# Local attention without its twenty products that nobody reads

## The edit

The helper `keep_swa` and its ten calls are left out: two products ahead of each of `values(4)` to `values(7)`, two on either side of the turning of the last block's heads, four behind the scores of groups 8 and 9, and two ahead of each of `values(8)` and `values(9)`. Twenty products in all, of 320 columns each. Every other instruction stays in its order.

```diff
-        def keep_swa(n):
-
-            for i in range(n):
-                mm(bank[3][:, 0:T], hT[:, 0, 0:P], hT[:, i, :], start=True, stop=True)
-
...
             probs(i)
             if i < 6:
                 scores(*GROUPS[i + 2])
-            keep_swa(2)
             values(i)
-        keep_swa(2)
         turn_heads(2, range(0, 5))
-        keep_swa(2)
         read(pe, ("qkT", 2, 4))
         scores(*GROUPS[8])
         scores(*GROUPS[9])
-        keep_swa(4)
         for i in (8, 9):
             probs(i)
-            keep_swa(2)
             values(i)
         read(pe, ("spv", 4, 1))
```

## The computation

```python
def swa_prompt(q, k, v, sinks):
    ...
    s = jnp.einsum('bnqhgd,bnkhd->bnhgqk', qc, kw).astype(F32) * (C_HDIM ** -0.5)
    s = jnp.where(valid[None, :, None, None, None, :], s, -jnp.inf)
    p = sink_softmax(s, sinks)
    o = jnp.einsum('bnhgqk,bnkhd->bnqhgd', p.astype(v.dtype), vw)
    return o.reshape(B, L, C_HEADS * C_HDIM)

# odd layer
mp = swa_prompt(qp, kp, vp, attn_sinks[j]) @ attn_w_out[j]
ms = swa_sample(qs, ks, vs, cache_swa_k[j], cache_swa_v[j], attn_sinks[j]) @ attn_w_out[j]
...
xp = xp + cross_attn(...)      # then the top-2-of-8 mixture of experts
```

## Where the time went without the edit

| | |
|---|---|
| time, median of 3 | 1569.37 us (1568.97 to 1571.93) |
| the profiled execution's own time | 1570.64 us |
| its span | 1568.9 us |
| TensorE busy | 1504.5 us (96%) |
| VectorE busy | 1071.3 us (68%) |
| ScalarE busy | 881.4 us (56%) |
| mean granted clock of TensorE | 0.986 |
| TensorE's share of the chain that ended last | 82% |

### Its profile

How to read it: one execution, slowest core, us unless ns; L and a number is a source line. 1 busy time by engine, 2 the same in 40 slices (tenths; PEclk the granted TensorE clock), 3 DMA queues, 4 the chain that set the end, 5 groups by cost and what they waited for, 6 DMA issues and landing times.

```text
span 1568.9 us, 22038 instructions
## 1 busy us (share of the span) xinstructions
PE 1504.5 (96%) x7900; PEld 1248.6 (80%) x7900; DVE 1071.3 (68%) x1031; ACT 881.4 (56%) x977; POOL 153.4 (10%) x160
## 2 busy tenths in 40 slices
PE   6998999899999999999899999999999999999995
PEld 6996657699999964578787888888888888888884
DVE  5667323555454416645568988989888898988984
ACT  4454113553333233434467777777777777777773
POOL 2012001120000011001143010100001010000100
PEclk9999999999999999999999999999999999999998
DMA  9432323255553479201099999999999999999992
GB/s 287 158 108 88 134 78 127 61 145 148 155 139 111 147 261 289 108 11 55 1 354 404 387 382 391 379 395 388 383 388 382 391 379 396 387 384 388 382 389 81
DMA packets 240976, 393.13 MB, mean 251 GB/s; under 512 B 11523, under 2 KB 110550, under 8 KB 240886
## 3 DMA queue, kind: packets, MB, share of 16 engines
q1 hardware_dynamic: 234214, 372.32, 66.4%
q0 software_dynamic: 6448, 19.73, 4.2%
q10 hardware_dynamic: 256, 0.34, 0.1%
HBM read 367.38 MB, written 26.28 MB: 251 GB/s over the span
## 4 chain that ended last, share of the span: by engine, by line
PE 82%; DVE 4%; ACT 2%; DMA 2%; issue 1%; SPq 0%; POOL 0%; DVEq 0%; POOLq 0%; ACTq 0%
PE bank L1462 27%; PE bank L1480 15%; PE bank L1235 10%; PE bank L957 5%; PE bank L1256 4%; PE bank L1063 4%; PE bank L1269 3%; PE bank L1466 3%; PE bank L942 2%; PE bank L933 2%; PE bank L1490 1%; DMA view<-in_moe_w 1%; PE bank L1169 1%; PE bank L1319 1%; PE bank L1326 1%
## 5 line engine op out<-in xcount | busy, mean ns | idle before, releaser
L2620 DVE TENSOR_TENSOR part<-view,part 128x2048 fp32r<-128x2048 f32 x264 | 604.0, 2291 | 80.4 <-ACT part L1955 78.9
L1955 ACT ACTIVATE part<-view 128x2048 fp32r<-128x2048 f32 x264 | 506.4, 1918 | 120.9 <-PE bank L1462 76.3
L1462 PE MATMUL bank<-part,xg 128*128 128x512 f32 x1920 | 452.4, 393 | 2.2 <-ACT view L1592 2.0
L1462 PEld LDWEIGHTS bank<-part,xg 128*128 128x128 f32 x1920 | 358.7, 188 | 77.9 <-issue 2.1
L1480 PE MATMUL bank<-part,hidT 128*128 128x512 f32 x1056 | 250.2, 391 | 0.0
L1480 PEld LDWEIGHTS bank<-part,hidT 128*128 128x128 f32 x1056 | 196.9, 188 | 40.6 <-DVE part L2620 0.2
L1235 PE MATMUL bank<-hT,ffn_w 128*128 128x320 f32 x1056 | 155.5, 309 | 2.6 <-DVE view L2098 2.6
L1235 PEld LDWEIGHTS bank<-hT,ffn_w 128*128 128x128 f32 x1056 | 155.0, 188 | 3.1 <-DVE view L2098 2.9
L957 PE MATMUL bank<-h,e_tile 128*128 128x320 f32 x576 | 88.3, 315 | 9.5 <-DVE e_tile L2065 9.5
L957 PEld LDWEIGHTS bank<-h,e_tile 128*128 128x128 f32 x576 | 86.6, 192 | 10.5 <-DVE e_tile L2065 10.4
L1256 PE MATMUL bank<-gT,ffn_w 128*128 128x320 f32 x528 | 77.6, 309 | 0.0
(11 more groups left out here) (313 smaller groups left out, 1593.5 us busy)
## 6 DMA issues: line engine op xcount, KB each, us to landing
view<-in_moe_w SPq DMA_DIRECT2D x528, 512.0 KB, 11.6
view<-in_ffn_w SPq DMA_DIRECT2D x44, 512.0 KB, 5.1
slots<-view SPq DMA_DIRECT2D x5, 2560.0 KB, 21.1
view<-in_even_w_in SPq DMA_DIRECT2D x6, 2048.0 KB, 11.5
view<-in_ffn_w SPq DMA_DIRECT2D x8, 1408.0 KB, 6.2
view<-in_attn_w_in SPq DMA_DIRECT2D x3, 2048.0 KB, 7.8
view<-in_xattn_w_k SPq DMA_DIRECT2D x2, 2048.0 KB, 9.9
view<-in_xattn_w_v SPq DMA_DIRECT2D x2, 2048.0 KB, 8.7
```

Source lines behind the costliest of these rows:

```text
L1462: ins = mm(H[g][w], xg[x][:, at], part[u % 3][r][:, (2 * c + w) * 512:(2 * c + w + 1) * 512], start=begin and n == 0, stop=done and n == 2)
L1955: A(part[u % 3][0], RAW[u % DEEP], ACT.Copy).then_inc(sg("split_hi"), 1)
L2620: V.tensor_tensor(part[u % 3][1], RAW[u % DEEP], part[u % 3][0].bitcast(F32), ALU.subtract).then_inc(sg("split_lo"), 1)
```

## A guess before measuring

Local attention was taken as a chain of waits between TensorE and VectorE, where only products making TensorE late give time: 4.5 us saved, 3.1 lost to half clock, net about 1.4 less. Forecast 1568.0 us, range 1564.6 to 1571.8.

## Measured

New time over old: 1.0045, so close to no change.

The changed kernel is slower: 1577.47 us (median of 20 runs, 1573.05 to 1584.65) beside 1571.12 us for the kernel before in the same comparison (20 runs, 1567.79 to 1575.67). The ratio is 1.0045, with a 95% interval of 1.0032 to 1.0058, so about 7 us are lost, although twenty products fewer are executed.

A forecast was written before the change was run, and what follows sets the result against it.

The forecast's parts named there:

- the way to the other side: Half clock through most of local attention and longer into the output projection: 8 us lost against 4.5 saved, near 1573 us.
- Step 1: Ahead of group 4's values product: the pair, 2.50 us at half clock, is on the path; about 2.2 us come back.
- Step 2: Pairs around the turning give 1.3 and perhaps 0.4 us; those ahead of groups 7, 8 and 9 give 0.2 each.
- Step 3: Half clock costs 3.1 us: 0.6 on each of two values products, 1.0 on transposes, 0.9 around group 4 and output projection.
- Step 4: TensorE idle behind the last scores, about five microseconds: half clock for groups 8 and 9; longer elsewhere may take 0.9 us.
- Step 5: What comes behind local attention waits for this stage, so the net shift, about 1.4 us less, should reach the end.

## Review

### Why the prediction was wrong

It said 1568.0 us (1564.6 to 1571.8), with 4.5 us saved on TensorE's path and 3.1 lost to the clock. The kernel took 1577.5 us beside 1571.1, about 7 us more by the ratio of 1.0045. The mechanism, longer half clock on TensorE, was named, as an entry on the loss side and as the way to the other side; its size was wrong: the gains on TensorE's path were nearly as large as forecast, and the clock cost about 11 us in the traces where 3.1 was put down.

**The main cause: groups 8 and 9, the last two of the ten groups of local attention, ran at half clock throughout.** Leaving out only the four products behind the last scores and the pairs ahead of the values products of groups 8 and 9 took 1580.8 us beside 1570.0, a ratio of 1.0049 (1.0033 to 1.0066), at least as much as the whole change (1.0045). Leaving out the other twelve gave 1.0004 (0.9989 to 1.0020), no difference that can be told. In the trace of the changed kernel the time from the transposes of group 8 to the output projection rose from 11.0 to 16.5 us. Each values product went from 2.96 to 4.97 us and each group's transposes from 1.09 to 1.97: 2 x (2.01 + 0.88) = 5.8 us, less 0.12 us for each of the two missing pairs, which is the 5.5 us of the rise.

**Step 1, the pair of group 4 is on the path and gives 2.2 us: true for its own place, but nothing remains.** The values product of group 4 did start 2.3 us sooner (4.0 us behind the group's transposes instead of 6.3). But in the changed kernel the clock stayed low for longer. The values product takes 5.00 us instead of 3.58, the transposes of group 5 take 1.97 instead of 1.09, the scores behind them 2.92 instead of 1.56. With this pair alone left out the kernel took 1572.2 us beside 1570.1 (ratio 1.0008, interval 0.9996 to 1.0020). The prediction read this gain from an idle time of VectorE, 2.25 us behind that pair; it was a valid bound only as long as TensorE kept its speed.

**Step 2, other pairs on the path give 2.3 us: nearly right in their places, and again nothing remains.** The prediction put 1.3 us on the pair ahead of the turning of the last block's heads and 0.4 on the one behind it. From the values product of group 7 to the last scores took 4.85 us before (671.93 to 676.78) and 3.27 in the changed kernel (673.34 to 676.61), both at full clock: 1.6 us, where 1.7 was forecast. On three more pairs it put 0.2 us each; for that of group 8 a trace shows 0.12 at full clock (transposes to values 1.98 us instead of 2.10), and those of groups 7 and 9 were not seen at full clock without their products. Steps 1 and 2 together gave about 3.9 us ahead of group 8, and still the first part of the stage, from the transposes of group 4 to those of group 8, took 1.4 us longer in the changed kernel (35.47 us instead of 34.04). So its longer half clock cost an estimated 5.3 us there. In the timings gain and loss cancel: with all of the first twelve left out the ratio was 1.0004.

**Step 3, the price of the half clock, 3.1 us: the step that failed.** The values products were priced from one row, a values product of 3.58 us "at about half clock" beside 2.96 at full. That product began at 655.28, and the clock rose at 656.8: less than half of it ran at half clock. A whole one takes 4.97 to 5.00 us. The price of one product was therefore 2.0 us, where 0.6 was put down, and groups 8 and 9 alone cost 5.8 us, where the prediction had 2.2. For the first part and the output projection together it had 0.9, and the first part alone cost an estimated 5.3. That makes about 11 us, against some 4.1 gained, which is the 6.9 us by which the stage grew.

**Step 4, how long the half clock lasts.** The prediction saw it come for groups 8 and 9, because TensorE would sit idle for about five microseconds behind the last scores. It did come (679.0 to 702.9 us), but in this trace the idle time cannot have set it off: the clock fell 0.8 us before it began, and it was 3.0 us long. With only the four products behind the last scores left out, and with the last eight left out, it did fall inside that idle time (3.4 us). On all the rest, the first part and the output projection, the prediction put 0.9 us: it took the first stretch, 7 us before, as nearly given, and it became 24 us. In the output projection nothing changed: 3.4 us of half clock before and 3.6 after.

What the pairs of groups 8 and 9 do is shown by leaving them out. With only the four products behind the last scores left out, the pair of group 8 ran in the half-clock stretch and the clock was back after 7 us (ratio 1.0007). With only the pairs left out, the clock fell during the values product of group 8, without such a hole, and stayed low into the output projection (ratio 1.0033, interval 1.0017 to 1.0050). With both gone it was low for both groups. So the pairs carry most of the loss. A pair does not always bring the clock back, though: with only the pair of group 4 left out, that of group 5 ran at half clock and the clock stayed low for 9 us more, and with all of the first twelve left out it came back at 672.7 us without any of them. Which work ends a stretch, and when, is not shown.

**It is their columns and not the place of the instructions.** With the twenty products kept in place but cut to 16 columns each, the kernel took 1583.1 us beside 1570.1 (ratio 1.0075, interval 1.0056 to 1.0093), slower still than without them, though the two intervals just touch, and TensorE ran at half clock for 61 us in one piece.

**Step 5, the shift passes to the end: right.** The stage, from the transposes of group 4 to the output projection, took 6.9 us more in the trace (45.0 to 51.9), what came behind it 0.8 more, and 1.6 us of a difference ahead of it, where both kernels are equal, went the other way: 6.1 in all.

The Trainium skill, in "TensorE: Matmul & The Clock Gate", section "What's actually happening", says that the slow state is the default and that activity releases it. The direction agrees: with the twenty products gone the mean granted clock was 0.964 to 0.975, with them 0.976 to 0.987. But work on the engine did not always release it: from 664 to 666 us the changed kernel shows TensorE busy for 2.00 of 2.00 us at a granted clock of 0.50, and so it stays up to 672 us.

What stays open: how much the first part loses on average. The traces without the pair of group 4 have 24 us of half clock there, all three of them. Of the four that keep all twelve, three have 7 us and one, without the last eight, has 17. And the traced execution of the kernel before had a mean clock of 0.986 where the median of 25 others was 0.983, so its first part may be shorter than usual. The ratio of the kernel without the first twelve says that on average loss and saved time cancel within 0.2%.

### What to carry to other kernels

Products that nobody reads can be worth more than their own time. Before they are taken out, price the useful products behind them at half clock, from a row that lies wholly in a half-clock slice: here 4.97 us against 2.96, not the 3.58 of a row in which the clock changed. Test each filler (a product issued only to keep TensorE at work) by itself: the pairs just ahead of the values products of the last two groups cost about 0.12 us each at full clock and were worth about 5 us together, while the first twelve could go or stay. A filler of 16 columns in place of 320 was no cheap middle way, as it gave the slowest kernel of all; sizes between were not tried.

### What the runs showed of the hardware that was not expected

- A busy TensorE can stay at half clock. In the changed kernel its records fill all slices from 652 to 666 us, and the granted clock is 0.50 in each of them; with 16 columns in the fillers it was 0.50 for 61 us.
- The clock can fall without a long hole: with the pairs of groups 8 and 9 left out it fell at about 690 us, where the longest idle time of TensorE in the ten microseconds before was 1.04 us. In the changed kernel it fell at 679.0 us, while TensorE was at work on scores and before its idle time of 3.04 us.
- A pair of 320 columns that ran at half clock did not always end it: with the pair of group 4 left out, that of group 5 (662.33 us, 2.50 long) was followed by a values product of 5.01 us and 9 us more of half clock.
- The same instructions got different lengths of half clock in two executions: 7 us in the kernel before, 17 us in the kernel without the last eight products, whose order of instructions differs only behind this part. The part took 34.0 us in the one and 37.6 in the other.
- Half clock makes a values product of sixteen records 1.7 times as long (2.96 to 4.97 us), and a pair of 320 columns 1.9 times as long (1.34 to 2.50 us).
